# Reordering the query stage: row copies first on ScalarE, and four tiles of rotated queries turned inside the first attention block

**Profile.** One profiled execution on the slowest core, in us unless ns is written; L12 is line 12 of the kernel. 1 busy time (PEld: TensorE's weight loads), 2 busy tenths in 40 slices (PEclk: granted clock), 3 DMA queues, 4 the chain that ended last, 5 costly groups with the idle time before them and its releaser, 6 DMA issues.

```text
span 1011.4 us, 12430 instructions
## 1 busy us (share of the span) xinstructions
PE 976.7 (97%) x4557; PEld 801.9 (79%) x4557; DVE 649.4 (64%) x780; ACT 447.6 (44%) x759; POOL 429.0 (42%) x343
## 2 busy tenths in 40 slices
PE   4899999998999999999999999999999999999997
PEld 0688877797878887888888888888888888878885
DVE  5638977677624469985764764764756865747753
ACT  1482256877612576534243243243243442634442
POOL 1333785699522240065455455445442300037503
PEclk9899999999999999999999999999999999999999
DMA  8903200645015252645535545545547998664632
GB/s 319 376 14 103 83 1 1 198 136 167 1 43 167 84 166 63 185 168 157 181 142 156 178 146 157 174 149 156 171 152 274 316 355 330 245 211 163 216 117 113
DMA packets 119960, 165.19 MB, mean 163 GB/s; under 512 B 8726, under 2 KB 61786, under 8 KB 119900
## 3 DMA queue, kind: packets, MB, share of 16 engines
q1 hardware_dynamic: 119900, 164.40, 48.7%
HBM read 124.26 MB, written 40.11 MB: 163 GB/s over the span
## 4 chain that ended last, share of the span: by engine, by line
PE 88%; DVE 4%; ACT 3%; DMA 2%; issue 1%; SPq 1%; POOL 0%; POOLq 0%; ACTq 0%; DVEq 0%
PE PS L2272 40%; PE PS L2306 21%; PE PS L1944 18%; PE PS L2007 3%; PE PS L2133 2%; DMA ADAS<-in_w_ada 2%; PE PS L2145 1%; ACT PR L1071 1%; DVE HT L1398 1%; ACT PT L1087 1%; ACT HTf L948 1%; DVE PT L1592 1%; PE PS L2221 1%; ACT PR L1080 0%; DVE NEGM L1579 0%
## 5 line engine op out<-in xcount | busy, mean ns | idle before, releaser
L2306 PE MATMUL PS<-RE 128*128 128x512 f32 x924 | 210.2, 389 | 0.0
L2306 PEld LDWEIGHTS PS<-RE 128*128 128x128 f32 x924 | 173.5, 188 | 36.4 <-issue 0.5
L1398 DVE TENSOR_TENSOR RE<-REraw,RE 128x1024 fp32r<-128x1024 f32 x77 | 106.4, 1413 | 73.9 <-ACT RE L1237 72.4
L1237 ACT ACTIVATE RE<-REraw 128x1024 fp32r<-128x1024 f32 x77 | 81.4, 1061 | 100.2 <-DMA REraw<-t_scratch 65.5
L2272 PE MATMUL PS<-HT,WS 128*128 128x512 f32 x528 | 123.4, 389 | 0.1
L2272 PE MATMUL PS<-HB,WS 128*128 128x512 f32 x528 | 123.2, 389 | 0.0
L2272 PEld LDWEIGHTS PS<-HT,WS 128*128 128x128 f32 x528 | 99.0, 188 | 21.0 <-issue 0.5
L2272 PEld LDWEIGHTS PS<-HB,WS 128*128 128x128 f32 x528 | 99.1, 188 | 20.6
L2272 PE MATMUL PS<-HT,W 128*128 128x512 f32 x480 | 110.8, 390 | 0.0
L2272 PEld LDWEIGHTS PS<-HT,W 128*128 128x128 f32 x480 | 89.9, 188 | 18.6
L1794 DVE TENSOR_TENSOR SG<-PS,PV 128x512 f32<-128x512 f32 x22 | 15.1, 684 | 96.6 <-PE PS L2272 85.8
(11 more groups left out here) (274 smaller groups left out, 1846.4 us busy)
## 6 DMA issues: line engine op xcount, KB each, us to landing
REraw<-h_scratch SPq DMA_DIRECT2D x77, 256.0 KB, 4.9
h_scratch<-SG SPq DMA_DIRECT2D x55, 256.0 KB, 2.4
TW<-in_w_down SPq DMA_DIRECT2D x22, 512.0 KB, 4.6
t_scratch<-TW SPq DMA_DIRECT2D x44, 256.0 KB, 5.0
REraw<-t_scratch SPq DMA_DIRECT2D x44, 256.0 KB, 5.3
ADA<-in_w_ada SPq DMA_DIRECT2D x10, 1024.0 KB, 9.2
REraw<-in_w_down SPq DMA_DIRECT2D x33, 256.0 KB, 5.9
X<-in_x SPq DMA_DIRECT2D x16, 512.0 KB, 8.8
```

Of the source, the lines that this page charges most:

```text
L1237: act.activation(RE[e][:, HI], REraw[e][:, LO], ACT.Copy).then_inc(S["d_hi"], 1)
L1398: dve.tensor_tensor(out_, full, hi.bitcast(F32), ALU.subtract).then_inc(ready, 1)
L2306: ins = pe.matmul(PS[:, D_BASE[p] + j, :], RE[e][:, a, 0, tok(j)], RE[e][:, b, 1, :], start=p in (1, 2, 7) and i == 0 and x_ == 0, stop=i ...
```

**Old kernel.**

| what | before |
|---|---|
| median of 3 runs (lowest to highest) | 1013.39 us (1012.55 to 1013.85) |
| profiled execution | 1013.13 us, span 1011.4 us |
| busy share of the span, PE / DVE / ACT / POOL | 97% / 64% / 44% / 42% |
| PE's share of the chain that ended last | 88% |
| chain of the window: two column sums of the gate (L1956) | from 155.25, 1.72 us |
| chain: query product 3 and latent product 1 | from 160.08, 2.08 us |
| chain: first scores of block 7 (L2133) | from 173.35, 2.30 us |
| chain: first row maximum (L1579) | from 175.73, 1.24 us |
| chain: products of block 7's values (L1944) | from 197.07, 5.69 us |
| chain: ACT's table load before the first exponential | from 177.23, 1.28 us |
| ACT's two copies of one head's turned probabilities (L1087, x2) | 1.08 us |

**Reference program.**

```python
q = einsum('bsr,rhd->bshd', rmsnorm(cq_raw, g_q), w_uq)     # 4 heads, 128 + 64 columns
q_nope, q_rope = q[..., :128], q[..., 128:]
q_rope = apply_rope(q_rope, cos, sin)                        # rotate by position
q_lat = einsum('bshd,chd->bshc', q_nope, w_uk)
# for each block of 128 queries
s = (einsum('bqhc,bkc->bhqk', ql, c_kv) + einsum('bqhr,bkr->bhqk', qr, k_rope)) * SM_SCALE
p = softmax(where(mask, s, -inf))
o = einsum('bqhc,chv->bqhv', einsum('bhqk,bkc->bqhc', p, c_kv), w_uv)
# pooling mixer: trailing means over 2, 4, 8, 16 tokens, minus the token itself
y_pool = einsum('bsgc,gcd->bsgd', pooled, w_pool) * pool_scale
x = x + gt1 * (concat(y_mla, y_pool) @ w_o)
# a SwiGLU feed-forward layer and a final norm follow
```

**Change tried.**

- ACT copies all eight tiles of rotary rows before it makes the high parts of the third and fourth pooled groups; DVE makes the low part of the second pooled group before the fourth group's pooled values.
- QRD has four buffers instead of three and lies elsewhere, with ropeQ behind it.
- The loop of the query stage turns only the first four rotated tiles. The other four are turned in block 7 of the attention, one behind each head's scores, in PSUM banks 4 and 5. ACT copies each to QS behind the head's exponential and the normalised row of the head before; DVE takes its low part behind the head's row maximum and reciprocal. The turning of probabilities waits for the last of these low parts, and ACT copies head 0's turned probabilities behind head 3's exponential instead of ahead of it.
- The two column sums of the gate move from step 1 to step 3 of the loop and to banks 0 and 1; the gate's copies move with them.

```diff
--- before.py
+++ after.py
@@ -90,8 +90,8 @@
     UR = at("UR", 0, [P, GROUPS, PADW + SEQ], F32R)
     WIN = at("WIN", 16.25, [P, 2, PADW + SEQ])
     ropeK = at("ropeK", 16.25, [P, 2, NT, 2, RH])
-    ropeQ = at("ropeQ", 16.25, [P, 2, HEADS, 2, RH])
-    QRD = at("QRD", 18.25, [P, 3, HEADS, 2, ROPE])
+    QRD = at("QRD", 52, [P, 4, HEADS, 2, ROPE])
+    ropeQ = at("ropeQ", 60, [P, 2, HEADS, 2, RH])
     WP = at("WP", 24.5, [P, 2, GROUPS, P], F32R)
     WPraw = at("WPraw", 26.5, [P, GROUPS, P])
     HT = at("HT", 32, [P, 2, KT, SEQ], F32R)
@@ -347,6 +347,12 @@
     PM_IN_BLOCK = ((), (0,), (1,), (2, 3), (4, 5), (6,), (7,), ())
 
     MIX_BANK = (1, 3, 0, 2)
+
+    ROPE_SOON = 4
+
+    def rope_bank(i):
+
+        return (2 if i < ROPE_SOON else 4) + i % 2
 
     GORDER = list(range(GROUPS - 1, -1, -1))
 
@@ -775,16 +781,16 @@
 
         def rotate(i, t):
             pool.wait_ge(S["qr_raw"], i + 1)
-            if i >= 3:
-                pool.wait_ge(S["qr_T"], i - 2)
+            if i >= 4:
+                pool.wait_ge(S["qr_T"], i - 3)
             q = QRAW[:, t].rearrange("p h (a d) -> p h a d", a=2)
             for table, trig in ((0, COS), (1, SIN)):
                 wide = trig[:, t:t + 1, :].rearrange("p (o a) d -> p o a d", o=1).broadcast_to([P, HEADS, 2, RH])
                 ins = pool.tensor_tensor(ropeQ[:, table], q, wide, ALU.mult)
             then(ins)
 
-            pool.tensor_tensor(QRD[:, i % 3, :, 0, 0:RH], ropeQ[:, 0, :, 0], ropeQ[:, 1, :, 1], ALU.subtract)
-            pool.tensor_tensor(QRD[:, i % 3, :, 0, RH:ROPE], ropeQ[:, 1, :, 0], ropeQ[:, 0, :, 1],
+            pool.tensor_tensor(QRD[:, i % 4, :, 0, 0:RH], ropeQ[:, 0, :, 0], ropeQ[:, 1, :, 1], ALU.subtract)
+            pool.tensor_tensor(QRD[:, i % 4, :, 0, RH:ROPE], ropeQ[:, 1, :, 0], ropeQ[:, 0, :, 1],
                                ALU.add).then_inc(S["qr_rot"], 1)
             pool.wait_ge(S["qr_rot"], i + 1)
 
@@ -1021,8 +1027,10 @@
         for i, t in enumerate(BLOCKS):
             act.wait_ge(S["qr_done"], i + 1)
             act.activation(QRAW[:, t].rearrange("p h d -> p (h d)"), PS[:, 2 + i % 2, 0:HEADS * ROPE], ACT.Copy).then_inc(S["qr_raw"], 1)
-            if i in (1, 3, 5):
-                pooled_hi((i + 1) // 2)
+            if i == 1:
+                pooled_hi(1)
+        pooled_hi(2)
+        pooled_hi(3)
 
         def pm_y(m):
 
@@ -1039,7 +1047,12 @@
         def qr_twice(i):
 
             act.wait_ge(S["qr_rot"], i + 1)
-            act.activation(QRD[:, i % 3, :, 1], QRD[:, i % 3, :, 0], ACT.Copy).then_inc(S["qr_dup"], 1)
+            act.activation(QRD[:, i % 4, :, 1], QRD[:, i % 4, :, 0], ACT.Copy).then_inc(S["qr_dup"], 1)
+
+        def qr_hi(i):
+
+            act.wait_ge(S["qr_T"], i + 1)
+            act.activation(QS[:, :, tok(BLOCKS[i])], PS[:, rope_bank(i), :].rearrange("p (h n) -> p h n", h=HEADS), ACT.Copy).then_inc(S["qr_hi"], 1)
 
         for m in range(8):
             pm_y(m)
@@ -1053,10 +1066,12 @@
             act.activation(QN[:, i % 3, HI], PS[:, 4 + i % 2, :], ACT.Copy).then_inc(S["qn_hi"], 1)
             if i >= 2:
                 ql_hi(i - 2)
-            act.wait_ge(S["qr_T"], i + 1)
-            act.activation(QS[:, :, tok(t)], PS[:, 2 + i % 2, :].rearrange("p (h n) -> p h n", h=HEADS), ACT.Copy).then_inc(S["qr_hi"], 1)
-            if i < NT - 3:
-                qr_twice(i + 3)
+            if i < ROPE_SOON:
+                qr_hi(i)
+            if i == 0:
+                qr_twice(3)
+            elif i >= 6:
+                qr_twice(i - 2)
         ql_hi(6)
         ql_hi(7)
 
@@ -1109,13 +1124,17 @@
         act.wait_ge(S["pm_y"], 8)
         for n_ in range(NT):
             for h in range(HEADS + 1):
-                if n_ == 0 and h == HEADS:
-                    turned_hi(0, 0)
-                elif n_ >= 1 and h < HEADS and n_ + h > 1:
+                if n_ >= 1 and h < HEADS and n_ + h > 1:
                     turned_hi(n_ - 1, h)
                 if h >= 1:
                     softmax_exp(n_, BLOCKS[n_], h - 1)
                     normalise(4 * n_ + h - 2)
+                    if n_ == 0:
+                        qr_hi(ROPE_SOON + h - 1)
+                        if h < 3:
+                            qr_twice(ROPE_SOON + h + 1)
+                        if h == HEADS:
+                            turned_hi(0, 0)
             paired = n_ >= 3 and n_ % 2 == 1
             if paired:
                 out_hi((n_ - 3) // 2, 0)
@@ -1458,7 +1477,7 @@
 
             dve.wait_ge(S["colsum"], (3, 4, 9, 10)[n_])
             gt = GT1 if n_ < 2 else GT2
-            dve.tensor_copy(gt[:, half(n_ % 2)], PS[:, 6 + n_ % 2 if n_ < 2 else n_ % 2, :]).then_inc(S["gt_ready"], 1)
+            dve.tensor_copy(gt[:, half(n_ % 2)], PS[:, n_ % 2, :]).then_inc(S["gt_ready"], 1)
 
         wu_lo(0)
         wu_lo(1)
@@ -1539,8 +1558,8 @@
         pool_lo(0)
         last_window()
         pooled(2)
+        pool_lo(1)
         pooled(3)
-        pool_lo(1)
         pool_lo(2)
         pool_lo(3)
         dve.wait_ge(S["wuk_hi"], 1)
@@ -1557,15 +1576,20 @@
             dve.wait_ge(S["ql_hi"], i + 1)
             lo(QLlo[:, h, half(hf)], PS[:, 6 + i % 2, :], QLhi[:, h, half(hf)], S["ql_lo"])
 
+        def qr_lo(i):
+
+            dve.wait_ge(S["qr_hi"], i + 1)
+            ts = tok(BLOCKS[i])
+            lo(QS[ROPE:P, :, ts], PS[ROPE:P, rope_bank(i), :].rearrange("p (h n) -> p h n", h=HEADS), QS[ROPE:P, :, ts], S["qr_lo"])
+
         for i, t in enumerate(BLOCKS):
             dve.wait_ge(S["qn_hi"], i + 1)
             lo(QN[:, i % 3, LO], PS[:, 4 + i % 2, :], QN[:, i % 3, HI], S["qn_lo"])
             if i >= 2:
                 ql_lo(i - 2)
-            dve.wait_ge(S["qr_hi"], i + 1)
-            lo(QS[ROPE:P, :, tok(t)], PS[ROPE:P, 2 + i % 2, :].rearrange("p (h n) -> p h n", h=HEADS),
-               QS[ROPE:P, :, tok(t)], S["qr_lo"])
-            if i == 0:
+            if i < ROPE_SOON:
+                qr_lo(i)
+            if i == 3:
                 gate(0)
                 gate(1)
         ql_lo(6)
@@ -1615,6 +1639,8 @@
                     if n_ == 0 and h == 1:
                         ql_lo(NT - 1)
                     inv_sum(4 * n_ + h - 2)
+                    if n_ == 0:
+                        qr_lo(ROPE_SOON + h - 1)
                 if n_ >= 1 and h < HEADS:
                     turned_lo(n_ - 1, h)
                 if n_ == 6 and h >= 1:
@@ -1950,9 +1976,9 @@
             ch = DVE_CHUNKS[o_]
             pe.wait_ge(S["acc_done"], 2 * o_ + 2)
             if ch in (4, 5, 10, 11):
-                gt, bank = (GT1, 6 + ch % 2) if ch < 6 else (GT2, ch % 2)
-                if ch == 4:
-                    pe.wait_ge(S["modcols"], 1)
+                gt, bank = GT1 if ch < 6 else GT2, ch % 2
+                if ch < 6:
+                    pe.wait_ge(S["pm_y"], 8)
                 pe.matmul(PS[:, bank, :], ONES[:], gt[:, half(ch % 2)], start=True, stop=True).then_inc(S["colsum"], 1)
                 return
             col = 4 * ch
@@ -2081,8 +2107,6 @@
         def q_latent(i):
             h = i % 4
             pe.wait_ge(S["qn_lo"], i + 1)
-            if i == 0:
-                pe.wait_ge(S["gt_ready"], 2)
             if i >= 2:
                 pe.wait_ge(S["ql_lo"], i - 1)
             product(PS[:, 6 + i % 2, :], [(WUK[:, a, h, :], QN[:, i % 3, b, :]) for a, b in PASSES]).then_inc(S["ql_done"], 1)
@@ -2090,20 +2114,23 @@
         def turn_rope(i):
             pe.wait_ge(S["qr_dup"], i + 1)
             pe.wait_ge(S["qr_raw"], NT)
-            if i >= 2:
+            if i >= 2 and i not in (ROPE_SOON, ROPE_SOON + 1):
                 pe.wait_ge(S["qr_lo"], i - 1)
+            if i == ROPE_SOON:
+                pe.wait_ge(S["qn_lo"], NT)
             for h in range(HEADS):
-                ins = pe.transpose(PS[:, 2 + i % 2, h * P:(h + 1) * P], QRD[:, i % 3, h].rearrange("p a d -> p (a d)"), IDENT[:])
+                ins = pe.transpose(PS[:, rope_bank(i), h * P:(h + 1) * P], QRD[:, i % 4, h].rearrange("p a d -> p (a d)"), IDENT[:])
             ins.then_inc(S["qr_T"], 1)
 
         for i in range(NT):
             q_nope(i)
-            if i == 1:
+            if i >= 2:
+                q_latent(i - 2)
+            if i == 3:
                 col_sum(2)
                 col_sum(3)
-            if i >= 2:
-                q_latent(i - 2)
-            turn_rope(i)
+            if i < ROPE_SOON:
+                turn_rope(i)
         q_latent(NT - 2)
 
         QL = (QLhi, QLlo)
@@ -2113,12 +2140,11 @@
             m = 4 * n_ + h
             if m == 0:
                 pe.wait_ge(S["ql_lo"], 4)
-                pe.wait_ge(S["qr_lo"], 4)
-                pe.wait_ge(S["pm_y"], 8)
-            elif m == 1:
-                pe.wait_ge(S["qr_lo"], NT)
+                pe.wait_ge(S["qr_lo"], ROPE_SOON)
+                pe.wait_ge(S["gt_ready"], 2)
             elif m == 16:
                 pe.wait_ge(S["ql_lo"], 8)
+                pe.wait_ge(S["qr_lo"], NT)
```

(8 more changed lines are left out.)

**Effect.** The kernel now needs 1.1% more time.

The changed kernel takes 1024.97 us (median of 4 runs, 1024.66 to 1025.61), the kernel before 1013.62 us beside it (1012.55 to 1015.71). That is 11.35 us slower by the medians. The ratio on record is 1.0106 with a 95% interval of 1.0093 to 1.0119, or 9.4 to 12.1 us: far more than the runs scatter. The span of the profiled execution went from 1011.4 to 1023.2 us.

A forecast was written before the change was run, and what follows sets the result against it. PE was taken to set the pace from 153 to 173 us, a DVE-ACT relay in block 7. Loss 10.0 us (24.3 against 14.3) less 0.8 gain gives 9 us: 1022.0 us, range 1018.0 to 1025.5.

The forecast's parts named there:

- A loss of 9 us: Whole kernel: 10.0 us lost in block 7 less the gain of 0.8 us ahead of it, nearly all of it staying.
- The relay: Block 7, DVE and ACT: maximum, scaling, exponential, normalised row, copy, low part close a ring, about 4.9 us per head, 19.8 for four.
- From the last low part to block 6's first exponential: End of block 7: two turns, next block's scores, another turn and copies take about 4.5 us.
- The gain ahead of block 7: Query stage: 1.76 us of turns leave, column sums cost 1.72, product 3 starts 0.8 earlier; about 0.8 us gained.
- The room in block 7: Block 7, 175.7 to 197.1 us: PE waits, and a relay between DVE and ACT sets the pace.
- The rival: Block 7: DVE and ACT find the copies released, the ring never closes, only the gain is left; 1012.5 us, no separate chance.

**Why the prediction was right.**

The forecast was slower, 1022.0 us with a range of 1018.0 to 1025.5; the changed kernel took 1024.97 us, inside the range, 3 us above the forecast and near its upper end. A loss of 9 us was worked out, and 11.35 us were measured. The main cause of the loss is an in-order relay between ScalarE and VectorE in block 7: the low part of a late rotated tile stood on VectorE ahead of the next head's row maximum and waited for a copy that stood on ScalarE behind the exponential and the normalised row. That made 4.93 us for each head, and TensorE, which could turn the probabilities only behind the last low part, waited 9.1 us at the end of it. With each low part one head later and every instruction kept, the stretch from the first scores to block 7's values fell from 36.3 to 31.5 us. With the other in-order waits of the late tiles undone as well it was 24.8 us, against 23.9 us in the kernel before.

- The relay. Predicted: 4.9 us per head, 19.8 us from the first row maximum to the last low part. Measured: 4.93 us, and 20.0 us (from 175.51 to 195.54 us). This term, most of the sum, was right, and it came from six durations of the profile before and the order of two programs.
- From the last low part to block 6's first exponential. Predicted 4.5 us, measured 6.5 us (from 195.54 to 202.00 us). This is the term that was mis-sized: its pieces were priced at the higher clock. TensorE came out of its 9.1 us wait at the lower of its two clock levels: eight transposes took 1.94 us instead of 0.91, the scores behind them 2.87 instead of 2.03. Filled with transposes that nobody reads, the same wait left the clock up, and the stretch was 1.7 us shorter. The Trainium skill, page "TensorE: Matmul & The Clock Gate", section "Why this matters for your kernels", advises to keep long idle gaps out between bursts of matmuls, because the clock falls; the trace agrees for the 9.1 us wait, with a granted clock of 0.50 behind it.
- The gain ahead of block 7. Predicted 0.8 us, measured 0.90 us (36.46 to 35.56 us from the first rotary product to the first scores), with part of the reasoning wrong. The loop was to be reached some 2 us earlier. It was reached 1.1 us later, 16.22 us behind the first rotary product instead of 15.14. The wait of 1.70 us for the copied rotary rows was gone, but one of 2.06 us came for the first pooled product's copy, which ScalarE reached only behind the fourth group's high part. In all TensorE waited no longer than before (2.06 us against 2.20 us); it was late because the pooled products behind that wait ran at the lower clock, with a granted clock of 0.58 from 149 to 152 us. Put alone on the kernel before, the new order of row copies and pooled parts ran at 1.0011 of it. It cost the changed kernel nothing, since without it TensorE waited 0.88 us in the loop for a query part whose copy stood behind GpSimd's rotations: with and without the new order the stretch from the first rotary product to the first scores was 35.56 and 35.57 us. Either way some 0.9 us of the 1.76 us of the four turns is left. The predicted sum met the measured one partly by luck.
- The room in block 7. The prediction called it a stretch in which TensorE waits; that was too strong. In the kernel before TensorE waited there 1.00 us for the first exponential and 0.27 us for turned probabilities; it was busy for 22.6 of the 23.9 us from the first scores to block 7's values, ScalarE for 19.3. So of four turns of 0.44 us, 1.76 us in all, about two had room. With only two tiles turned there, behind the second head's scores, the stretch stayed at 23.8 us; all four, freed of the relay, cost 0.9 us.
- Account of the loss in block 7: 36.32 - 23.88 = 12.44 us is made of TensorE's waits, 9.10 + 0.82 against 1.00 + 0.27, so 8.65 us; four turns, 1.76 us; and the lower clock, (1.94 - 0.91) + (2.87 - 2.03) = 1.87 us. Together 12.28 us. Less the 0.90 us gained ahead of it that leaves 11.4 us, and 11.35 us were measured. From block 7's values to the end the changed kernel took 813.9 us against 814.3, so nearly all of the loss stayed, as forecast.
- The rival, that ScalarE and VectorE would find the copies released and the relay never close, was wrong for this order. Its condition comes true when the low parts stand later and the late tiles have banks of their own: then the kernel ran at 0.9990 of the kernel before.

**What to carry to other kernels.**

Before moving small work into a stretch where an engine waits, follow its copies through the in-order programs of the other engines: a piece that depends on engine X's step k must not stand on engine Y ahead of what X's step k+1 needs, or both lock into one chain per step. Put the consumer one step later, give the piece buffers of its own and look at every place that waits for the last of the pieces, since here each undone wait of TensorE showed the next one (9.1, 4.6, 3.2, 0.2 us); the same work was then almost free (24.8 against 36.3 us for the stretch). Count a wait of TensorE at more than its length where the clock falls behind it: here that was 1.7 us behind one of 9.1 us, and about 1.2 us behind one of 2.06 us.

**What the runs showed of the hardware.**

A wait of 2.06 us on TensorE was followed by the lower clock too. Ahead of it the engine had been busy without a gap; behind it the granted clock was 0.77 from 147 to 149 us and 0.58 from 149 to 152, and at 1.00 again from 152. Without its waits, TensorE needed 14.16 us from the first rotary product to the first step of the loop, against 12.94 us in the kernel before for the same work. In the kernel before a wait of 1.70 us stood nearby and the clock stayed at 1.00 in the same windows. All six kernels with the wait of 2.06 to 2.08 us had a clock of 0.92 from 136 to 157 us. With ScalarE's copies of the first two pooled products ahead of the fourth group's high part as well, where the longest wait was 0.70 us, it was 1.00. What exactly made the difference was not tried apart.

The table load ahead of the first exponential took 1.28 us in the trace of the kernel before and in that of the changed one. The Trainium skill gives the same price, 1283 ns, on its page "ScalarE activation tables: per-element evaluation and per-set limits", section "What a function is on this engine".

A wait for two semaphores can be put down to the wrong engine: the 2.06 us were written to VectorE's low part. With the same order of row copies on the kernel before the wait was 2.08 us under the same name, and it fell to 0.70 us when ScalarE's copy was moved ahead.
